# A bidirectional state-space scan: segment sums from split cumulative sums in float32r

## The diff under test

Before, each segment sum was a product of masks and scaled masks. After it, the cumulative sums themselves are kept (a copy beside the exponent in the stage ahead), split into a float32r part and its rest, turned to rows (8 heads x 2 directions x 2 parts make 32 rows of each side, 64 in all), and the segment sum of one direction and 4 heads is one float32r product of 128 rows: 64 rows of signed ones and sums, 64 rows of zeros. A second float32r product, identity times a closed half of -1e30, shuts the other half ahead of the exponent. Each direction has its own exponents, and VectorE's mask products go. GpSimd adds the skip term, and the closing adds come in another order. Core of the diff:

```diff
@@ the projection stage, store
+                        if dst is eac:
+                            act.activation(pl.dtr[:, :, cols], src[:, :, cols], ACT.Copy)
                         ins = act.activation(dst[:, :, cols], src[:, :, cols], ACT.Exp)
@@ scan, GpSimd
+            for i in range(2):
+                pool.memset(raw(steps[i][ROWS:P, :, :]), 0.0).then_inc(q["padded"], 1)
+                pool.memset(raw(picks[i][ROWS:P, :, :]), 0.0).then_inc(q["padded"], 1)
+            pool.wait_ge(q["padded"], 4)
...
+            def add_skip(o):
...
+                pool.wait_ge(q["skip_in"], y + 1)
+                pool.wait_ge(q["y2"], y + 1)
+                pool.tensor_tensor(t2[:, :], t2[:, :], xskip[s][:, :], ALU.add).then_inc(q["y4"], 1)
+            end_factor(0)
+            factors(0)
             for o in range(TT):
-                factors(o)
+                if o + 1 < TT:
+                    end_factor(o + 1)
+                add_skip(o)
+                if o + 1 < TT:
+                    factors(o + 1)
@@ scan, TensorE
+            def turn(r):
+                if r == 0:
+                    pe.wait_ge(q["sides_in"], 4)
+                else:
+                    pe.wait_ge(q["kept"], r)
+                for i, c in enumerate(rounds[r]):
+                    tr = pe.transpose(pl.bank(5)[0:ROWS, P * i:P * (i + 1)],
+                                      raw(sides[:, c, :, :, :]).rearrange("p a b h -> p (a b h)"), pl.c(IDENT))
+                tr.then_inc(q["turned"], 1)
             def segments(o):
-                pe.wait_ge(q["up_in"], y + 1)
-                if y >= 2:
-                    pe.wait_ge(q["exp_done"], y - 1)
-                for g in range(GROUPS):
-                    for d, (m, up) in enumerate(((AFTER, up_f), (BEFORE, up_b))):
-                        mm = pe.matmul(pl.bank(2 * (y % 2) + g), pl.c(m),
-                                       up[:, 4 * g:4 * g + 4, :].rearrange("p h l -> p (h l)"),
-                                       start=(d == 0), stop=(d == 1))
-                mm.then_inc(q["seg_full"], 1)
+                pe.wait_ge(q["steps_in"], y + 1)
+                if y == 0:
+                    pe.wait_ge(q["shut_in"], 3)
+                    pe.wait_ge(q["padded"], 4)
+                for d, exp in enumerate(("exp_f", "exp_b")):
+                    if y >= 1:
+                        pe.wait_ge(q[exp], y)
+                    for g in range(GROUPS):
+                        out = pl.bank(2 * d + g)
+                        pe.matmul(out, ident[:, :], shut[d][:, :, :].rearrange("p h l -> p (h l)"),
+                                  start=True, stop=False)
+                        mm = pe.matmul(out, picks[y % 2][:, d, :],
+                                       steps[y % 2][:, 4 * g:4 * g + 4, :].rearrange("p h l -> p (h l)"),
+                                       start=False, stop=True)
+                    mm.then_inc(q["seg_full"], 1)
             def states(o):
-                    pe.wait_ge(q["g_done"], y + 1)
+                    pe.wait_ge(q["e_done"], y + 1)
@@ the order of TensorE
             for o in range(TT - 1):
                 backward(o)
-                if o == 3:
+                if o < len(rounds):
+                    turn(o)
+                if o == 4:
                     segments(0)
                     products(0)
@@ scan, ScalarE: build_steps in the place of ups
+                act.wait_ge(q["kept"], y // 4 + 1)
+                src = turned_sides[:, P * y:P * (y + 1)]
+                for d in range(2):
+                    act.activation(picks[y % 2][0:ROWS, d, :], src, ACT.Identity, bias=one[0:ROWS, d:d + 1],
+                                   scale=sign[0:ROWS, d:d + 1])
+                for h in range(CH):
+                    ins = act.activation(steps[y % 2][0:ROWS, h, :], src, ACT.Identity, bias=high[0:ROWS, h:h + 1],
+                                         scale=low[0:ROWS, h:h + 1])
+                ins.then_inc(q["steps_in"], 1)
             def exponents(o):
-                act.activation(e_f[o % 2][:, :, :].rearrange("p h l -> p (h l)"),
-                               pl.ps[:, 1024 * (y % 2):1024 * (y % 2 + 1)], ACT.Exp).then_inc(q["exp_done"], 1)
+                for d, (e, done) in enumerate(((e_f, "exp_f"), (e_b, "exp_b"))):
+                    act.wait_ge(q["seg_full"], y * 2 + d + 1)
+                    act.activation(e[o % 2][:, :, :].rearrange("p h l -> p (h l)"),
+                                   pl.ps[:, 1024 * d:1024 * (d + 1)], ACT.Exp).then_inc(q[done], 1)
@@ the order of ScalarE
+            for d in range(2):
+                for i in range(2):
+                    act.activation(sides[:, :, i, 2 * d, :], plain(d), ACT.Copy).then_inc(q["sides_hi"], 1)
+            keep(0)
+            build_steps(skipped)
+            keep(1)
+            build_steps(skipped + 1)
+            for r in range(2, len(rounds)):
+                keep(r)
+            exponents(skipped)
@@ scan, VectorE: gated
-                for m, g in ((UPTO, g_f), (FROM, g_b)):
-                    ins = dve.tensor_tensor(g[:, :, :], gp, pl.c(m).unsqueeze(1).broadcast_to([P, GROUPS, P]),
-                                            ALU.mult)
-                ins.then_inc(q["g_done"], 1)
...
+                for e, done in ((e_f[s], "exp_f"), (e_b[s], "exp_b")):
+                    dve.wait_ge(q[done], y + 1)
+                    for k in range(GROUPS):
+                        half = e[:, 4 * k:4 * k + 4, :]
+                        product = pl.bank(4)[:, P * k:P * (k + 1)].unsqueeze(1).broadcast_to([P, 4, P])
+                        ins = dve.tensor_tensor(half, half, product, ALU.mult)
                 ins.then_inc(q["e_done"], 1)
@@ scan, VectorE: the closing adds
-                dve.tensor_tensor(t1[:, :], t1[:, :], t2[:, :], ALU.add).then_inc(q["y3"], 1)
-                dve.tensor_tensor(t1[:, :], t1[:, :], xskip[s][:, :], ALU.add).then_inc(q["y4"], 1)
             def close(o):
                 dve.tensor_tensor(t1[:, :], t1[:, :], pl.bank(5), ALU.add).then_inc(q["y5"], 1)
                 dve.wait_ge(q["y5"], y + 1)
+                dve.wait_ge(q["y4"], y + 1)
+                dve.tensor_tensor(t1[:, :], t1[:, :], t2[:, :], ALU.add).then_inc(q["y3"], 1)
+                dve.wait_ge(q["y3"], y + 1)
                 dve.wait_ge(z_in[s], 16 * (y // 2 + 1))
                 dve.tensor_tensor(pl.mixc[:, c, :], t1[:, :], zt[s][:, :], ALU.mult).then_inc(q["y_done"], 1)
@@ scan, VectorE: at the start of the stage
+            split_sides()
+            constants()
+            dve.sem_inc(q["folded"], 1)
+            closed_halves()
             dve.memset(hb[:, 0, :], 0.0).then_inc(cleared, 1)
```

More of the change, by code:

```diff
@@ L1622, in scan @@
     zt = [at(f"{tag}_z{s}", [P, 512], F32, kb=22 + 2 * s) for s in range(2)]
-    up_f, up_b = (at(f"{tag}_up{d}", [P, CH, P], F32, kb=26 + 4 * d) for d in range(2))
+    ROWS = 8 * CH
+    steps = [at(f"{tag}_steps{i}", [P, CH, P], F32R, kb=26 + 4 * i) for i in range(2)]
+    picks = [at(f"{tag}_picks{i}", [P, 2, P], F32R, kb=68 + i) for i in range(2)]
+    sides = at(f"{tag}_sides", [P, TT, 2, 4, CH], F32R, kb=52)
+    turned_sides = at(f"{tag}_turned_sides", [ROWS, TT * P], F32, kb=63)
+    shut = [at(f"{tag}_shut{d}", [P, 4, P], F32R, kb=kb) for d, kb in enumerate((74, 184))]
+    ident = at(f"{tag}_ident", [P, P], F32R, kb=189)
+    fold, low, high = (at(f"{tag}_{x}", [P, n], F32, kb=kb)
+                       for x, n, kb in (("fold", 32, 189.5), ("low", CH, 189.625), ("high", CH, 189.6875)))
+    sign, one = (at(f"{tag}_{x}", [P, 2], F32, kb=kb) for x, kb in (("sign", 189.75), ("one", 189.78125)))
     both = lambda name, shape, kb0, kb1: [at(f"{tag}_{name}{s}", [P, *shape], F32, kb=kb)
@@ L1629, in scan @@
     hf = [at(f"{tag}_hf{s}", [P, 512], F32, kb=48 + 2 * s) for s in range(2)]
-    g_f, g_b = (at(f"{tag}_g{d}", [P, GROUPS, P], F32, kb=55 + d) for d in range(2))
     t1, t2 = (at(f"{tag}_t{d}", [P, 512], F32, kb=57 + 2 * d) for d in range(2))
     xskip = both("skip", [512], 61, 187)
-    dt, dta, eac, cdec, wde = pl.dt, pl.dta, pl.eac, pl.cdec, pl.wde
+    dt, eac, cdec, wde = pl.dt, pl.eac, pl.cdec, pl.wde
     xde = [at(f"{tag}_xde{s}", [P, 512], F32, kb=70 + 2 * s) for s in range(2)]
@@ L1652, in scan @@
     z_in = [sem(f"z_in{s}") for s in range(2)]
-    names = ("xfe_in", "xd_in", "skip_in", "up_in", "seg_full", "exp_done", "g_full", "g_done", "e_done",
+    names = ("xfe_in", "xd_in", "skip_in", "steps_in", "seg_full", "exp_f", "exp_b", "g_full", "e_done",
              "st_full", "h_scaled", "hf_done", "off_full", "diag_full", "y1", "y2", "y3", "y4", "y5", "y_done",
-             "sq_done", "e_taken")
+             "sq_done", "sides_hi", "sides_in", "turned", "kept", "folded", "shut_in", "padded")
     q = {n: sem(n) for n in names}
@@ L1662, in scan @@
     output = lambda o: o - skipped if skipped <= o < TT else None
-    ups_of = ((UPTO, up_f, FW), (FROM, up_b, BW))
```

(102 more changed lines are left out.)

## What the kernel has to compute

```python
acum = jnp.cumsum((dt * a).reshape(bsz, nc, C_CHUNK, nh), axis=2)
...
seg = acum[:, :, :, None, :] - acum[:, :, None, :, :]
lmat = jnp.exp(jnp.where(causal[None, None, :, :, None], seg, -jnp.inf))
scores = jnp.einsum('bclhn,bcshn->bclsh', ch, bh) * lmat
y_diag = jnp.einsum('bclsh,bcshp->bclhp', scores, xd)
y_off = jnp.einsum('bclhn,bchpn->bclhp', ch, h_start) * jnp.exp(acum)[..., None]
return (y_diag + y_off).reshape(bsz, n, nh, hp), h_final
```

## Baseline

| | |
|---|---|
| median of 3 runs | 3463.29 us (3462.68 to 3465.38) |
| the profiled execution | 3464.08 us, span 3462.3 us |
| TensorE (PE) busy | 3258.0 us, 94% |
| VectorE (DVE) busy | 1803.3 us, 52% |
| GpSimd (POOL) busy | 1370.6 us, 40% |
| ScalarE (ACT) busy | 1003.8 us, 29% |
| scan stage, layer 0 | about 673 to 794 us of the span |

### Profiler output for the unedited kernel

One profiled execution on the slowest core, in us unless ns is written; L12 is line 12 of the kernel. 1 busy time (PEld: TensorE's weight loads), 2 busy tenths in 40 slices (PEclk: granted clock), 3 DMA queues, 4 the chain that ended last, 5 costly groups with the idle time before them and its releaser, 6 DMA issues. The chain is left out here.

```text
span 3462.3 us, 44540 instructions
## 1 busy us (share of the span) xinstructions
PE 3258.0 (94%) x16996; PEld 2738.3 (79%) x16996; DVE 1803.3 (52%) x2906; ACT 1003.8 (29%) x2022; POOL 1370.6 (40%) x1001
## 2 busy tenths in 40 slices
PE   4979989999999999999998979989899999999997
PEld 4768878778788888888886759878677788888886
DVE  8377958695673333333235867926686511211224
ACT  5257742361430000000003347732342300000003
POOL 0154213354434344344434353222344454454454
PEclk9979999999999999999999979999999999999999
DMA  8200023003111212111111600020022111111111
GB/s 330 74 1 1 1 106 101 21 25 122 55 50 67 67 67 69 64 61 61 42 37 68 244 18 1 1 67 31 16 77 85 49 55 48 42 55 48 42 52 52
DMA packets 69809, 214.13 MB, mean 62 GB/s; under 512 B 6816, under 2 KB 19104, under 8 KB 68256
## 3 DMA queue, kind: packets, MB, share of 16 engines
q1 hardware_dynamic: 62224, 183.86, 15.4%
q10 hardware_dynamic: 7440, 28.34, 2.3%
HBM read 192.78 MB, written 19.40 MB: 61 GB/s over the span
## 5 line engine op out<-in xcount | busy, mean ns | idle before, releaser
L205 PE MATMUL ps<-h_hi,f_whi 128*128 128x512 f32 (+1 forms) x1760 | 651.0, 370 | 3.5 <-DVE f_gated L3276 3.5
L206 PE MATMUL ps<-h_lo,f_whi 128*128 128x512 f32 (+1 forms) x1760 | 649.3, 369 | 0.0
L207 PE MATMUL ps<-h_hi,f_wlo 128*128 128x512 f32 (+1 forms) x1760 | 648.9, 369 | 0.0
L3276 DVE TENSOR_TENSOR f_gated<-f_gated,ps 128x512 f32<-128x512 f32 (+1 forms) x110 | 69.7, 634 | 812.5 <-PE ps L207 811.2
L3090 POOL TENSOR_TENSOR f_whi<-f_wraw,small 128x1024 fp32r<-128x1024 f32 x130 | 247.6, 1904 | 556.4 <-PE ps L207 529.6
L3287 DVE SCALAR_TENSOR_TENSOR x_res<-ps,mod,x_res 128x512 f32<-128x512 f32 (+1 forms) x448 | 308.5, 689 | 245.1 <-PE ps L207 243.9
L205 PEld LDWEIGHTS ps<-h_hi,f_whi 128*128 128x128 f32 x1760 | 332.5, 189 | 60.9 <-DVE f_gated L3276 3.9
L206 PEld LDWEIGHTS ps<-h_lo,f_whi 128*128 128x128 f32 x1760 | 332.4, 189 | 55.7 <-issue 1.0
L207 PEld LDWEIGHTS ps<-h_hi,f_wlo 128*128 128x128 f32 x1760 | 332.4, 189 | 55.2
L205 PE MATMUL ps<-f_ahi,f_whi 128*128 128x512 f32 (+1 forms) x896 | 337.9, 377 | 0.5 <-DVE x_res L3287 0.5
L3092 POOL TENSOR_TENSOR f_wlo<-f_wraw,f_whi 128x1024 fp32r<-128x1024 f32 x130 | 327.0, 2515 | 10.2
(11 more groups left out here) (299 smaller groups left out, 6452.4 us busy)
## 6 DMA issues: line engine op xcount, KB each, us to landing
f_wraw<-in_w_ffn SPq DMA_DIRECT2D x130, 512.0 KB, 3.2
ada_w<-in_w_ada SPq DMA_DIRECT2D x80, 512.0 KB, 5.3
later_w<-in_w_ada ACTq DMA_DIRECT2D x32, 512.0 KB, 3.2
o_wraw<-in_w_out SPq DMA_DIRECT2D x28, 512.0 KB, 3.3
wrawc<-in_w_in SPq DMA_DIRECT2D x26, 512.0 KB, 4.3
wrawab<-in_w_in SPq DMA_DIRECT2D x16, 512.0 KB, 6.3
x_res<-x_spill SPq DMA_DIRECT2D x6, 1024.0 KB, 8.7
x_res<-in_xT SPq DMA_DIRECT2D x8, 640.0 KB, 7.4
```

Of the source, the lines that this page charges most:

```text
L205: pe.matmul(out, w_hi, h_hi, start=first, stop=False)
L206: pe.matmul(out, w_hi, h_lo, start=False, stop=False)
L207: return pe.matmul(out, w_lo, h_hi, start=False, stop=last)
L3276: dve.tensor_tensor(g, g, pl.bank(3 + c, tn), ALU.mult).then_inc(u_taken[c], 1)
```

## Forecast, written ahead of the run

The prediction took TensorE's order as the scan stage's bound, VectorE close behind: 18 rounds saving 1.35 us each, 24 us, less 6 us for the heads, net about 18 us, giving 3445 us, range 3434 to 3456.

## Timing with the edit

The kernel now needs 0.64% less time.

The changed kernel took 3441.68 us (median of 4 runs, 3441.14 to 3442.47) against 3462.98 us of the kernel before beside it: 21.3 us less, a ratio of 0.9936 (95% interval 0.9925 to 0.9948). The profiled execution has a span of 3440.7 us against 3462.3 us.

The account below looks back on a forecast made before the run.

Parts of the forecast that it names:

- TensorE's term: Scan rounds: eight float32r products (some 1.8 us) replace four float32 segment products (3.65 us); TensorE's round falls about 1.6 us, to 8.4.
- TensorE the bound with VectorE close behind: Scan rounds: TensorE's order sets the 10.05 us round, VectorE nearly full; taken as 8.7 us after the change, saving 24 us.
- The closing adds beside GpSimd: Scan rounds: closing adds move behind the gating, where GpSimd works; VectorE's loop may come to 8.5 to 9 us.
- the stretch: VectorE's slower adds while GpSimd works, like the skip add's 1.343 us against 0.679; loop 8.5 to 9 us.
- the credit for the skip add: Scan rounds: moving the skip add to GpSimd was to take 1.343 us a round off VectorE.
- The heads, 6 us lost in all: Start of each layer's scan: small VectorE operations, turned sums waiting for ScalarE, first gating; estimated 3 us a layer given back.
- The other side: Scan: heads cost about 6 us a layer more, VectorE's loop stays 10 us, time 3472 us; slower by over 0.2%: chance 0.05.

## Review

### Why the prediction was right

The scan stage of each layer has a head, which ends with VectorE's first product of the offsets, then its forward rounds, one chunk each, and a tail. The prediction was 3445 us: 24 us saved in the rounds, 6 us given back in the heads.

**The main cause.** The change is 21.3 us faster because the forward rounds of the scan went from 10.04 to 8.60 us on average, 23.2 us over both layers, and this took two reliefs at once. TensorE's segment sums fell from four float32 products (3.49 us a round) to eight float32r products (1.92 us). VectorE's loop, which without any other change would have held the round at 9.42 to 10.03 us, fell to about TensorE's. Neither is worth anything alone: the changed kernel with float32 products put back took 3464.96 us against 3465.69 us of the kernel before, with rounds of 10.04 us; the kernel before with only its segment products in float32r took 3465.87 us, where VectorE filled the rounds that kept the full clock and the others lost more by a lower clock.

**TensorE's term, a fall of 1.6 us to 8.4 us a round: right.** The shorter rounds measure 8.45 us, with TensorE's products one behind the other. The term was read from the distance of two float32r starts ahead of the scan, 0.22 us. The Trainium skill, page "FP8 and Floating Point Precision", section "TensorE Precision Notes", says that true FP32 takes four passes through the array and that a reduced FP32 exists that only truncates. The trace agrees in the ratio: a float32 product of 512 columns showed as two records of about 0.44 us from start to start, a float32r product as one of 0.22 to 0.24.

**TensorE the bound with VectorE close behind, and 8.7 us a round: right.** The mean of the full rounds is 8.60 us. Every second round takes 8.45 us and is TensorE's alone; the others take 8.74 us, because VectorE's chain from the closing add to the state's add ends a little after the TensorE products that run beside it. The sum came out partly by luck: the prediction took 18 rounds at a gain of 1.35 us, 24 us; the rounds gave 23.2 us, which is 1.45 us for each of the 16 distances between them.

**The closing adds beside GpSimd: the stretch was right, the credit for the skip add was not.** The prediction let VectorE's busy time fall from 9.3 to 7.2 us a round and added the stretch beside GpSimd by judgement; busy time measured 7.9 us (18.34 us in 20, at 8.60 us a round). VectorE's add of two SBUF tiles took 1.37 us after the change, twice the 0.69 us of its fastest instance. But the prediction counted the skip add, 1.34 us, as a relief. With the skip add put back on VectorE the rounds stayed (134.71 us in all against 134.51), because GpSimd then finished earlier and the other add fell to 0.77 us. What the change took from VectorE is the two mask products, 0.82 us a round, and one long overlap with GpSimd; how the relief divides between them was not tried. The Trainium skill, page "SBUF — State Buffer", section "Who interferes with whom", says that a VectorE instruction with two SBUF inputs contends with a GpSimd instruction that reads SBUF, and that one with at most one SBUF input does not, outside VectorE's two-port modes. The trace agrees: the 72 gating operations of the changed kernel, with one input in PSUM, took 0.675 to 0.686 us each, beside GpSimd or not.

**The heads, 6 us lost in all: mis-sized.** The prediction put 3 us on each layer for the small operations at the start, for the turned sums that wait for ScalarE, and for the first gating. Layer 0 lost 6.4 us and layer 1 gained 3.1, so the heads cost 3.3 us net. In layer 0 the first two causes are real: from the last silu to VectorE's copy of the first backward state 3.4 us were added (15.50 us against 12.08), and TensorE's wait for ScalarE ahead of the transposes of the last chunks' sums, with the slow products behind it, cost 3.0 us, which a run with these transposes moved to a later place took away. TensorE also waited 2.23 us for the first gating in layer 0; the two groups of segment products in that head became about 1.4 us shorter each, so by an estimate from these rows the one roughly paid for the other. What the prediction missed was a gain. In layer 1 the small operations cost 3.8 us as well (12.31 us against 8.47), but the kernel before let TensorE wait 3.36 us there for ScalarE's scaled masks, and the products that followed took 6.08 us at a granted clock of 0.53 instead of 3.60 us. Two buffers for the steps ended that: with float32 products put back in the changed kernel there was no wait and the products took 3.60 us. Shorter products help there too: in the kernel before with float32r products alone, and one buffer still, the wait was 1.60 us. The wait stood in the trace of the kernel before.

**The other side.** The prediction said that a further 6 us a layer in the heads, with rounds of 10 us, would end at 3472 us. By its own terms, 18 us lost and 1 us saved, that is about 3480 us. Neither condition came true: the rounds took 8.60 us and the heads 3.3 us in all.

### What to carry to other kernels

When two engines fill a round within a few per cent of each other, take time from both in one change; each half tried by itself would have been thrown away here, at 1.0001 and 0.9997. Moving an elementwise operation of two SBUF tiles from VectorE to GpSimd need not relieve VectorE, as its next such operation may meet GpSimd's: here that one grew from 0.77 to 1.37 us. Read the heads of a stage in each of its instances: the same code cost 6.4 us in one layer and gave 3.1 in the other.

### What the runs showed of the hardware that I had not expected

A shorter TensorE program can run at a lower clock. With float32r products alone, TensorE idled 1.98 to 2.26 us in the rounds that VectorE filled, and the granted clock fell from 1.00 to between 0.84 and 0.90 over 20 us windows (a mixture of the two levels, 1.2 and 2.4 GHz). Not every such idle stretch was followed by a lower clock: in layer 0 rounds of 9.42 to 10.03 us at 0.99 to 1.00 stand beside full rounds of 11.15 to 12.81 us at 0.60 to 0.69. The changed kernel, whose TensorE idles for a fraction of a microsecond a round, kept 1.00.

When the skip add came back to VectorE, it took 0.69 us beside GpSimd's product in the rounds between 718 and 737 us, and it was GpSimd's next product that took 1.51 us instead of 1.04. In the kernel before both took longer in such a meeting, VectorE's add 1.42 us and GpSimd's products 1.49. So it does not always cost the same engine.

ScalarE's operations did not get cheaper with half the partitions: eight of 64x128 with a scale and a bias per partition took 3.18 us in a round, 0.40 each, where sixteen of 128x128 with a scale alone had taken 4.77 us, 0.30 each. The runs do not separate the bias from the other differences between the two.
